# A fused two-layer block: half of the contraction of mix, embedding gate and pool slabs 0 and 1 as fp32r pairs

**Profiler page.** How to read it: one execution, slowest core, us unless ns; L and a number is a source line. 1 busy time by engine, 2 the same in 40 slices (tenths; PEclk the granted TensorE clock), 3 DMA queues, 4 the chain that set the end, 5 groups by cost and what they waited for, 6 DMA issues and landing times.

```text
span 469.1 us, 7458 instructions; the slowest of 8 cores (459.0 to 469.1 us)
## 1 busy us (share of the span) xinstructions
PE 458.2 (98%) x3150; PEld 413.7 (88%) x3150; DVE 274.6 (59%) x400; ACT 240.6 (51%) x357; POOL 53.5 (11%) x51
## 2 busy tenths in 40 slices
PE   8899999999999999999999999999999999999995
PEld 4677888977777789988999999999999999999984
DVE  2750077936211397855232979988665843757672
ACT  4744612563341788864333676766565723541361
POOL 0024320000110222344000000000000000006100
PEclk9988899999999999999988899999999999888889
DMA  7969705820001744446769788989897788677861
GB/s 185 331 224 295 230 9 176 257 99 0 1 0 47 223 132 139 136 136 176 225 199 279 226 250 267 273 269 267 280 273 265 250 266 264 202 216 218 242 210 45
DMA packets 25824, 91.25 MB, mean 195 GB/s; under 512 B 3048, under 2 KB 3320, under 8 KB 25664
## 3 DMA queue, kind: packets, MB, share of 16 engines
q1 hardware_dynamic: 23760, 83.41, 57.6%
q0 software_dynamic: 1888, 7.35, 5.3%
q10 hardware_dynamic: 144, 0.04, 0.0%
HBM read 90.25 MB, written 0.52 MB: 194 GB/s over the span
## 4 chain that ended last, share of the span: by engine, by line
PE 83%; issue 6%; DVE 4%; ACT 3%; DMA 2%; SPq 1%; POOL 0%; POOLq 0%; DVEq 0%
PE PS L478 22%; PE PS L489 16%; PE PS L479 8%; PE PS L455 7%; PE PS L456 7%; PE PS L457 7%; PE PS L482 2%; DMA XRAW<-in_xt 2%; PE PS L737 2%; PE PS L725 1%; DVE WIN L1407 1%; PE PS L637 1%; ACT HIGH L792 1%; PE PS L659 1%; PE PS L481 1%
## 5 line engine op out<-in xcount | busy, mean ns | idle before, releaser
L1075 DVE TENSOR_TENSOR LOW<-RAW,HIGH 128x1024 fp32r<-128x1024 f32 (+2 forms) x110 | 128.7, 1193 | 33.7 <-ACT HIGH L792 33.4
L792 ACT ACTIVATE HIGH<-RAW 128x1024 fp32r<-128x1024 f32 (+2 forms) x110 | 110.9, 1023 | 61.0 <-DMA RAW<-in_w 60.7
L478 PE MATMUL PS<-ACT_A,HIGH 128*128 128x288 f32 x392 | 99.0, 342 | 0.4 <-DVE TMP L1119 0.2
L479 PE MATMUL PS<-ACT_A,LOW 128*128 128x144 f32 x392 | 90.1, 230 | 0.0
L478 PEld LDWEIGHTS PS<-ACT_A,HIGH 128*128 128x128 f32 x392 | 74.1, 189 | 2.0 <-issue 1.9
L479 PEld LDWEIGHTS PS<-ACT_A,LOW 128*128 128x128 f32 x392 | 75.3, 192 | 0.1
L478 PE MATMUL PS<-HID,HIGH 128*128 128x288 f32 x248 | 60.8, 339 | 0.8 <-DVE LOW L1075 0.8
L479 PE MATMUL PS<-HID,LOW 128*128 128x144 f32 x248 | 56.9, 229 | 0.0
L478 PEld LDWEIGHTS PS<-HID,HIGH 128*128 128x128 f32 x248 | 46.6, 188 | 1.1 <-DVE LOW L1075 1.1
L479 PEld LDWEIGHTS PS<-HID,LOW 128*128 128x128 f32 x248 | 47.3, 191 | 0.0
L1258 DVE TENSOR_REDUCE SM<-PS 128x1 f32<-128x384 f32 (+1 forms) x18 | 16.0, 888 | 37.0 <-PE PS L641 29.5
(11 more groups left out here) (258 smaller groups left out, 745.1 us busy)
## 6 DMA issues: line engine op xcount, KB each, us to landing
RAW<-in_w SPq DMA_DIRECT2D x147, 512.0 KB, 4.9
XTOK<-in_xtok POOLq DMA_DIRECT2D x8, 512.0 KB, 7.6
XRAW<-in_xt SPq DMA_DIRECT2D x7, 512.0 KB, 12.2
CONSTR_RAW<-in_constr POOLq DMA_DIRECT2D x1, 1164.0 KB, 10.9
RAW<-in_misc SPq DMA_DIRECT2D x3, 264.0 KB, 11.7
H<-in_xt POOLq DMA_DIRECT2D x1, 576.0 KB, 10.1
XRAW<-in_xt SPq DMA_DIRECT2D x2, 256.0 KB, 5.6
RAW<-in_w SPq DMA_DIRECT2D x2, 256.0 KB, 6.8
```

What stands on the lines that cost most here:

```text
L478: pe.matmul(both, high, mv, start=first, stop=False)
L479: ins = pe.matmul(low_o, low, mv[:, 0:T], start=False, stop=False)
L792: return act.activation(dst, src, ACT.Copy, **more)
L1075: return dve.tensor_tensor(dst, src, hi.bitcast(F32), ALU.subtract)
```

**Old kernel.**

| | before |
|---|---|
| time, median of 3 runs | 470.05 us (469.67 to 470.17) |
| profiled execution, its own time | 471.73 us |
| its span (slowest core) | 469.1 us |
| spans of the cores | 459.0 to 469.1 us |
| granted clock, cores 0 to 3 / 4 to 7 | 0.94 / 0.96 |
| TensorE busy | 458.2 us (98%) |
| VectorE / ScalarE / GpSimd busy | 274.6 (59%) / 240.6 (51%) / 53.5 us (11%) |
| DMA, mean | 195 GB/s |

**Task.**

```python
u = rms_norm(h, g_mix); z = u @ w_in                          # queries, keys, values, gates
mixed = gates[:, :, 0] * y_a + gates[:, :, 1] * y_b           # two kinds of attention
h = h + mixed @ w_mix_out                                     # "mix"
u = rms_norm(h, g_mlp)
h = h + square(relu(u @ w_ff1)) @ w_ff2                       # "up", "down"
ple_gate = sigmoid(rms_norm(h, g_ple) @ w_ple_gate)           # "ple": the embedding gate
h = h + ple_gate * (p @ w_ple_proj)
x = rms_norm(h, g_final)

n = rms_norm_2(x, norm_w_2)
u, gate = split(n @ pool_in_w)                                # "pool": slabs 0, 1 are u; 2, 3 are gate
pooled = trailing_mean(u, windows 2, 4, 8, 16) - u
y = (pooled @ group_w + group_b) * scale * silu(gate)         # "group"
out = rms_norm_2(x + y @ pool_out_w, final_norm_w)            # "out"
```

**Patch.** In mix0, mix1, ple0, ple1, pool0 and pool1 the first two of the four chunks are split as in the split stages and run as fp32r pairs, and the other two stay plain. The first half of the activations is split for that too. At the end of such a slab the two parts of PSUM are summed before anything else is done. The sums of squares over four blocks, until now a reduction, are two adds, and those of the first halves are made two chunks later. pool2 is copied out of PSUM before it is scaled, and the first half of the output is stored from ScalarE's queue. The rest renames signals. The diff, cut to its core:

```diff
--- before.py
+++ after.py
@@ -59,7 +59,8 @@
 SPLIT_STAGES = ("misc", "kb", "qb", "qa", "vb", "gate", "up", "down", "out")
 MISC = CHUNKS["misc"]
 FIRST = [c for pair in zip(MISC, CHUNKS["kb"]) for c in pair]
-SPLIT = FIRST + [c for c, (stage, _) in enumerate(ORDER) if stage.startswith(SPLIT_STAGES) and c not in FIRST]
+HALF_SPLIT = ('mix0', 'mix1', 'ple0', 'ple1', 'pool0', 'pool1')
+SPLIT = FIRST + [c for c, (stage, i) in enumerate(ORDER) if (stage.startswith(SPLIT_STAGES) or stage in HALF_SPLIT and i < 2) and c not in FIRST]
 MISC_W = 264
 SLABS = [name for name in STAGES if name not in ("misc", "kb", "vb")]
 AFTER = CHUNKS["fox0"][0]
...
         o = 160 * K
         ACT_A = at("ACT_A", o, [P, KT_D, 2, T], F32R)
         POOL_IN = at("POOL_IN", o, [P, KT_D, T])
+        MIXS = PLES = ACT_A[:, 4:8, :, :]
+        POOLS = at("POOLS", 109 * K, [P, 4, 2, T], F32R)
...
+        HALF_MOVES = {"mix": (MIXS, lambda k: half_low.of("mix", 0)), "ple": (PLES, lambda k: half_low.of("ple", k)),
+                      "pool": (POOLS, lambda k: half_low.of("pool", k))}
...
-            if name.startswith(SPLIT_STAGES):
+            if name.startswith(SPLIT_STAGES) or name in HALF_SPLIT and not name.startswith("mix"):
                 return slab_sum.of(name)
...
+            if name == "pool2":
+                return pg_copied.of()
...
@@ -459,7 +472,7 @@
             def dense(c):
 
                 name, i = chunk_of[c]
-                tile, ready = moves[name]
+                tile, ready = HALF_MOVES[name[:-1]] if name in HALF_SPLIT and i < 2 else moves[name]
...
-                        on.wait_ge(*norm_reduced.of("pool", half))
+                        on.wait_ge(*norm_reduced.of(name, half))
...
             def inputs(name, tile, half, gain, ready):
 
+                if half == 0 and f"{name}0" in HALF_SPLIT:
+                    for k in range(4):
+                        on.wait_ge(*ready(k))
+                        copy(HALF_MOVES[name][0][:, k, 0, :], H[:, k, :], scale=gain[:, k:k + 1]).then_inc(*half_high.up(name, k))
+                    return
                 for k in range(4 * half, 4 * half + 4):
                     on.wait_ge(*ready(k))
                     copy(tile[:, k, :], H[:, k, :], scale=gain[:, k:k + 1]).then_inc(*input_set.up(name, k))
...
-                if name.startswith(("up", "down")):
+                if name == "fox0":
+                    on.wait_ge(*mixed.of(0))
+                    copy(MIXS[:, :, 0, :], MIX[:, 0:4, :]).then_inc(*half_high.up("mix", 0))
+                if name.startswith(("up", "down")) or name in HALF_SPLIT and not name.startswith("mix"):
                     low_part(name)
+                if name == "down0":
+                    split_to(c + AHEAD + 1)
                 if name.startswith("mix"):
                     split_to(c + AHEAD + 1)
                     for k in range(4 * s, 4 * s + 4):
...
+                    if s == 1:
+                        for k in range(4):
+                            copy(POOL_IN[:, k, :], H[:, k, :], scale=GFN[:, k:k + 1]).then_inc(*input_set.up("pool", k))
...
+                    if name == "pool2":
+                        on.wait_ge(*last(name))
+                        on.wait_ge(*u_scaled.of(0))
+                        copy(v[:, :, 0:OWN], PS[:, banks_of(name):banks_of(name) + 4, 0:OWN]).then_inc(*pg_copied.up())
...
             copy(RES[:, 0:512], RES[:, 0:512], scale=R8[:, 0:1]).then_inc(*res_set[0].up())
+            on.wait_ge(*res_set[0].of())
+            act.dma_start(out[:, 0:512], RES[:, 0:512]).then_inc(*res_out[0].up())
+            on.wait_ge(*res_out[0].of())
...
             def reduce(name, half):
 
-                on.wait_ge(*norm_squared.of(name, half))
-                which = int(name == "pool")
-                dve.tensor_reduce(SQR[:, half, which, :], SQ[:, 2 * half + which, :, :].rearrange("p k t -> p t k"), AX.X, ALU.add).then_inc(
-                    *norm_reduced.up(name, half))
+                on.wait_ge(*norm_squared.of("pool" if name == "final" else name, half))
+                n = 2 if name == "final" else 1
+                sq = SQ[:, 2 * half:2 * half + n, :, :]
+                dve.tensor_tensor(sq[:, :, 0:2, :], sq[:, :, 0:2, :], sq[:, :, 2:4, :], ALU.add).then_inc(*norm_paired.up(name, half))
+                on.wait_ge(*norm_paired.of(name, half))
+                dve.tensor_tensor(SQR[:, half, 0:n, :], sq[:, :, 0, :], sq[:, :, 1, :], ALU.add).then_inc(*norm_reduced.up(name, half))
...
             def u_scale(half):
-                u, b0 = U[:, blocks(half), :], banks_of(f"pool{half}")
-                on.wait_ge(*pool_scale.of())
-                dve.tensor_tensor(u, PS[:, b0:b0 + 4, 0:T], per_token(SCALE[:, :]), ALU.mult).then_inc(*u_scaled.up(half))
+                u = U[:, blocks(half), :]
+                on.wait_ge(*pool_norm.of("scale"))
+                dve.tensor_tensor(u, tmp(f"pool{half}")[:, :, :], per_token(SCALE[:, :]), ALU.mult).then_inc(*u_scaled.up(half))
                 on.wait_ge(*u_scaled.of(half))
...
@@ -1324,19 +1359,27 @@
 
                 name = ends.get(c - 1, "")
                 s = int(name[-1]) if name else None
+                if name == "fox0":
+                    on.wait_ge(*half_high.of("mix", 0))
+                    less(MIXS[:, :, 1, :], MIX[:, 0:4, :], MIXS[:, :, 0, :]).then_inc(*half_low.up("mix", 0))
                 if name.startswith("up"):
                     low(HID[:, blocks(s), :, :], tmp(name)[:, :, :], "hid", s)
-                elif name.startswith("mix"):
-                    reduce("mlp", s)
-                elif name.startswith("down"):
-                    reduce("ple", s)
-                elif name.startswith("ple"):
-                    reduce("final", s)
-                    reduce("pool", s)
+                elif name in ("down0", "ple0") and {"down0": "ple0", "ple0": "pool0"}[name] in HALF_SPLIT:
+                    to, gain = ("ple", vec["g_ple"]) if name == "down0" else ("pool", GFN)
+                    for k in range(4):
+                        on.wait_ge(*half_high.of(to, k))
+                        tile = HALF_MOVES[to][0]
+                        dve.scalar_tensor_tensor(out=tile[:, k, 1, :], in0=H[:, k, :], scalar=gain[:, k:k + 1],
+                                                 in1=tile[:, k, 0, :].bitcast(F32), op0=ALU.mult, op1=ALU.subtract).then_inc(*half_low.up(to, k))
+                elif name in ("mix1", "down1", "ple1"):
+                    reduce({"mix1": "mlp", "down1": "ple", "ple1": "final"}[name], 1)
+                elif ends.get(c - 3) in ("mix0", "down0", "ple0"):
+                    reduce({"mix0": "mlp", "down0": "ple", "ple0": "final"}[ends[c - 3]], 0)
                 elif name == "pool0":
                     newton("pool")
-                    on.wait_ge(*root_kept.of())
-                    dve.tensor_tensor(SCALE[:, :], ROOT[:, :], RQ[:, :], ALU.mult).then_inc(*pool_scale.up())
+                    on.wait_ge(*pool_norm.of("root"))
+                    dve.tensor_tensor(SCALE[:, :], ROOT[:, :], RQ[:, :], ALU.mult).then_inc(*pool_norm.up("scale"))
+                    add_up("pool0")
                     u_scale(0)
                 if c not in ends:
                     continue
...
                 elif name.startswith("mix"):
                     on.wait_ge(*h_in.of())
-                    dve.tensor_tensor(h, h, sums, ALU.add).then_inc(*h_added.up("mix", s))
+                    dve.tensor_tensor(v, h, PS[:, b0:b0 + 4, T:2 * T], ALU.add).then_inc(*mix_part.up(s))
+                    on.wait_ge(*mix_part.of(s))
+                    dve.tensor_tensor(h, v, sums, ALU.add).then_inc(*h_added.up("mix", s))
                     for k in range(4 * s, 4 * s + 4):
                         on.wait_ge(*a_high.of("mlp", k))
...
                 elif name.startswith("ple"):
+                    add_up(name)
                     if s == 0:
                         newton("ple")
                     two = {q: slice(2 * (q % 2), 2 * (q % 2) + 2) for q in (2 * s, 2 * s + 1)}
                     for q, b in two.items():
-                        dve.tensor_tensor(v[:, b, :], sums[:, b, :], per_token(ROOT[:, :], 2), ALU.mult).then_inc(*ple_scaled.up(q))
+                        dve.tensor_tensor(v[:, b, :], v[:, b, :], per_token(ROOT[:, :], 2), ALU.mult).then_inc(*ple_scaled.up(q))
...
                 elif name == "pool1":
+                    add_up(name)
                     u_scale(1)
 
                     src = U
...
                     half, z = s - 2, tmp(name)[:, :, 0:OWN]
-                    dve.tensor_tensor(z, sums, per_token(SCALE[:, HALO:T]), ALU.mult).then_inc(*pg_scaled.up(half))
+                    if name == "pool2":
+                        on.wait_ge(*pg_copied.of())
+                    dve.tensor_tensor(z, z if name == "pool2" else sums, per_token(SCALE[:, HALO:T]), ALU.mult).then_inc(*pg_scaled.up(half))
...
@@ -1561,10 +1610,10 @@
                     fetch(c)
```

(61 more changed lines are left out.)

18 lines of the change are left out of this document (9 added, 9 removed).

**Estimate beforehand.** TensorE was taken to set the pace in mix, embedding gate and pool slabs. Pair clock gain -4.9, late clock +1.5, plain halves -1.1, new waiting +1.2 give -3.3 us: 470.05 to 466.8 us, range 463.5 to 469.8.

**Effect.** New time over old: 1.0324, so slower.

The changed kernel takes 485.69 us (484.98 to 486.67, 4 runs), the kernel before 470.11 us on the same chip (469.67 to 470.69, 4 runs): 1.0324 times as long, interval 1.0302 to 1.0345. It is 15.6 us slower. In most executions on the two chips of the experiments further down some cores ran at a lower mean clock (0.83 to 0.94) than the others, so times there are the median span of the cores whose mean clock was 0.96 or above, and whole-kernel times are only those of executions in which all eight cores were.

The account below looks back on a forecast made before the run.

Parts of the forecast that it names:

- the other side it had named: Six slabs: each plain half pulls neighbouring pairs to 0.81, nothing gained, slab-end waits leave 471.5 us; chance of slower 0.09.
- A pair costs as many cycles as the plain matmul: Six slabs: plain matmul 296 ns, 240 at full clock if pool0 ran at 0.81; pair 0.24 to 0.25 us; no cycles saved.
- The pairs are granted full clock beside plain halves: Mix, embedding gate, pool slabs: pairs get nearly full clock despite plain halves between them; the whole gain hangs on it.
- The size of the gain: 96 of 192 matmuls in six slabs become pairs, each saving 51 ns by clock: 4.9 us.
- two smaller clock terms: Around plain halves: 1.5 us lost as the clock returns late, 1.1 us won by their somewhat higher clock.
- That the splits and sums fit into idle time of ScalarE and VectorE, with one exception: Off TensorE: 12 more weight chunks split and two PSUM parts summed fit idle time, except at pool0's norm matmul.
- The one exception: Pool0's norm matmul: ple1's new sum adds 1.4 us to its chain, TensorE arrives 0.8 us earlier; 1.2 us new waiting.

**Why the prediction was wrong.**

The prediction was a gain of 3.3 us (466.8 us); it came out 15.6 us slower (485.69 against 470.11 us), beyond the other side it had named (471.5 us). The main cause: ScalarE and VectorE run their programs in order, and the splits and sums that the change adds stand in them behind, or in front of, the wrong work, so that TensorE waits 16.3 us for them, where it had waited 0.8 us before. With the same work in another order on these two engines the kernel took 473.0 and 474.3 us, beside 483.0 and 483.9 us for the changed kernel and 461.7 us for the kernel before, all on one other chip: order is half of the loss. The other half still shows as waits for the same two engines, and its cause was not tested.

**A pair costs as many cycles as the plain matmul: right.** At full clock a plain F32 matmul of 144 columns took 248 ns, and a pair of 288 and 144 columns 0.24 to 0.25 us. In the output slabs of the kernel before an fp32r matmul of 512 columns started every 0.26 us at 0.81, which is one column a cycle; by an estimate at that rate the pair's 432 columns would take 180 ns at 2.4 GHz, and the trace has 60 ns more. The Trainium skill, "FP8 and Floating Point Precision", TensorE Precision Notes, has true FP32 make four passes through the array; an estimate from that, at the same rate, is 4 x 144 / 2.4 GHz = 240 ns for the plain matmul, and the trace agrees with 248.

**The pairs are granted full clock beside plain halves: right in mix1, the embedding gate and pool, wrong in mix0.** On the profiled core mix1 ran at 1.00 (0.81 before), the embedding gate at 1.00 (0.85 before; the other cores 0.89 to 1.00), and the pairs of pool0 at 0.99 once they were past the wait. In mix0 all pairs of this core ran at 0.81, one every 0.28 us against 0.30 us for a plain matmul before, so little was won there, and on five of the eight cores mix0 fell to 0.50 for 3 to 7 us. The Trainium skill, "TensorE: Matmul & The Clock Gate", Part 1, knows a current limiter that takes a die to 13/16, 81.2%, when three or more of its cores run dense matmuls. The 0.81 in the trace agrees with the level; but on the two other chips the kernel before ran with all eight cores at 0.99 to 1.00, so there the measurement does not follow the Trainium skill. The size of the gain was about right too. With the waits left out, on the profiled cores mix took 17.1 us in place of 18.8 and the embedding gate 16.5 in place of 18.7, together 3.9 us less, while the up and down slabs took 1.5 us more (the clock was 0.97 in place of 1.00 in most of up). That roughly fits the whole: waits of 16.3 us and about 3.4 us of half clock make 19.7, and 15.6 were measured. The forecast's two smaller clock terms, 1.5 us lost as the clock comes back late after plain halves and 1.1 us won in these halves, no run shows by themselves; in the embedding gate of this core the clock stayed at 1.00.

**That the splits and sums fit into idle time of ScalarE and VectorE, with one exception: the step that failed.** Both engines did have idle time, ScalarE was 53% and VectorE 61% busy in the whole. But idle time of an engine with a fixed program can be used only by what stands next in it. At the end of ple0, the first slab of the embedding gate, ScalarE paused 3.50 us for VectorE while the weights of pool0 lay unrounded, because their rounding stood after the whole end of the slab; that end took from 401.83 to 412.04 us, while TensorE needed 8.1 us for ple1. TensorE waited 5.6 us, and ple1's end began 4.8 us late. With nothing changed but that ScalarE rounds the next two weight chunks early, ahead of the rest of the ends of ple0 and ple1, the cores' median span on a chip that grants nearly full clock was 12.3 us over that of the kernel before. Without that move it was 21.6 us over, on another such chip. The two roundings at ple0 fitted into the pause without waiting for memory, the wait for pool0's weights fell to 0.7 us, and that at pool0's norm matmul to 1.5 us. The Trainium skill, "PSUM — Partial Sum Buffer", Engine vs sequencer instructions, calls the queues of ScalarE, VectorE and GpSimd strict FIFO, and the trace agrees: the low part of a weight chunk waited 5.99 us with ready squares behind it.

**The one exception, the wait at the norm matmul of pool0 (the sum of squares), forecast at 1.2 us, was 6.0 us.** The place was right, the size was not. The squares were ready at 423.7 us, the sum took 1.2 us, and TensorE arrived at 423.6 us: with VectorE free the wait would have been 1.3 us, about the forecast. The other 4.7 us were VectorE waiting for ScalarE's rounding with the sum behind it. With nothing changed but the sum put ahead of the split the norm matmuls of a core waited 1.5 us in all where they had waited 7.9, and the span was 16.5 us over the kernel before in place of 21.6. Three waits were not forecast: 5.6 us for pool0's weights, 2.3 us at mix0, where the splits of its own first weights (2.4 us of VectorE) stand ahead of the activations and the activations' own split follows, and 1.9 us at the norm matmul of ple0, of the same kind as the one in pool0.

**The low clock behind the waits was not in the sum.** After each of the two long waits TensorE ran some 4 us at 0.50 (1.2 GHz), eight pairs at 0.45 instead of 0.24 us and eight plain matmuls likewise, 1.7 us each. Yet with six matmuls whose results nobody reads put into each of the two waits, on a chip that grants nearly full clock, the pairs kept 0.25 us and the kernel was at most 1.2 us faster (477.7 against 478.9 us), and level when each is set against the kernel before on its own chip: TensorE then waited 2.1 us for ScalarE at pool0's second half, where it had waited 0.5 us or less.

**How the loss divides.** On chips that grant the kernel before nearly full clock, half splitting mix alone cost 2.1 us of median span, mix and embedding gate 9.4 us, all six slabs 21.6 us. The loss is worst where a long slab end meets a short slab: ple1 takes TensorE 8.1 us, and the ends of ple0 and ple1 carry the sigmoid, two kinds of squares, the next stage's input and the copies for the residual. **What stays open:** the kernel with the same work in another order was still 10.5 us over the one before. Its waits are shown (3.4 us at the output slabs, 2.8 at mix0, 2.2 at pool0's second half, 2.1 at pool0's weights, 1.5 at the norm matmul), but no run took them away, and the kernel before was not traced on these chips, so how much of the 3.4 us it has itself is not known; whether half splitting can win anything at all on a chip that grants 0.94 was not measured without them.

**What to carry to other kernels.**

Before counting an engine's idle time as room for new work, walk through its program at the point where the work will stand: note what it waits for, what waits behind it, and whether its deadline comes before the end of what stands ahead. A faster slab also shortens the time in which the ends of the last ones must be done: here 8.1 us of matmuls against 10.2 us of slab end. And if a change wins only through the granted clock, its gain depends on the chip, while its waits stay: the two long ones were 5.6 and 6.0 us on the first chip and up to 5.6 and 6.0 us on another that grants more clock.

**What the hardware showed beyond that.**

The same kernel before took 470.1 us on one chip, at a granted clock of 0.94 to 0.97, and 461.7 and 461.9 us on two others at 0.99 to 1.00, and the change cost 15.6 us on the first and about 21.7 us on the third. On both chips TensorE came out of the wait ahead of pool0 (5.6 and 4.9 us) at half clock, with 0.45 us a pair for the next 4 us. Shorter waits went either way. Out of one of 2.1 us ahead of pool0, in the kernel with the other order, it came at full clock; out of the waits at mix0 on the first chip, 2.2 to 2.7 us, five of the eight cores came to 0.50 and three did not, though one of the five waited 2.2 us and two of the three 2.3. So the profile of the slowest core alone, which was one of the three, does not show what such a wait costs the others.
